# Products of the identity with itself in the rests of TensorE, in a two-model forward pass on one core

**Trace summary.** One profiled execution on the slowest core, in us unless ns is written; L12 is line 12 of the kernel. 1 busy time (PEld: TensorE's weight loads), 2 busy tenths in 40 slices (PEclk: granted clock), 3 DMA queues, 4 the chain that ended last, 5 costly groups with the idle time before them and its releaser, 6 DMA issues. The chain is left out here.

```text
span 4323.4 us, 45826 instructions
## 1 busy us (share of the span) xinstructions
PE 3779.5 (87%) x17243; PEld 2523.2 (58%) x17250; DVE 1707.9 (40%) x3694; ACT 639.9 (15%) x1578; POOL 1098.0 (25%) x1162
## 2 busy tenths in 40 slices
PE   7989999999978999999999997999776676766666
PEld 3455777744747888888999995465332222222222
DVE  2051231013730000000010104748778877877655
ACT  1121000013520000000000003143311111011011
POOL 0010000001500000000000000003577777777775
PEclk9999999999989999999999998989888888888888
DMA  3143675330019889888777764025999999999998
GB/s 112 51 166 118 233 253 190 102 136 0 20 59 269 306 293 311 306 308 295 260 256 251 255 233 140 25 101 205 351 411 401 420 419 413 418 417 415 418 417 354
DMA packets 548040, 1092.59 MB, mean 253 GB/s; under 512 B 37513, under 2 KB 335894, under 8 KB 547782
## 3 DMA queue, kind: packets, MB, share of 16 engines
q1 hardware_dynamic: 394714, 539.66, 36.9%
q0 software_dynamic: 150768, 546.25, 31.3%
q10 hardware_dynamic: 2428, 5.03, 0.3%
HBM read 1069.55 MB, written 21.30 MB: 252 GB/s over the span
## 5 line engine op out<-in xcount | busy, mean ns | idle before, releaser
L3280 PE MATMUL banks<-peer_ring,consts 128*128 128x512 f32 x1512 | 845.9, 719 | 366.0 <-DMA peer_ring<-in_peer_v_dram,peer_expert 366.0
L3280 PEld LDWEIGHTS banks<-peer_ring,consts 128*128 128x128 f32 x1512 | 338.6, 231 | 865.8 <-DMA peer_ring<-in_peer_v_dram,peer_expert 458.0
L3479 DVE SCALAR_TENSOR_TENSOR peer_ring<-peer_ring,banks 128x1024 f32<-128x1024 f32 x512 | 594.3, 1218 | 249.5 <-DMA peer_ring<-in_peer_u_dram,peer_expert 248.2
L3181 POOL DMA_INDIRECT peer_ring<-in_peer_u_dram,peer_expert x512 | 484.6, 946 | 526.1 <-POOLq L2806 345.1
L3181 POOL DMA_INDIRECT peer_ring<-in_peer_v_dram,peer_expert x512 | 489.5, 956 | 177.4 <-issue 144.1
L2028 DVE TENSOR_TENSOR experts_hid<-experts_gs,banks 128x128 f32<-128x128 f32 (+1 forms) x224 | 66.7, 298 | 1178.7 <-ACT experts_gs L1998 1178.7
L1905 PEld LDWEIGHTS banks<-rows_xt,experts_wg 128*128 128x128 f32 x3584 | 447.5, 192 | 46.6 <-issue 46.4
L1905 PE MATMUL banks<-rows_xt,experts_wg 128*128 128x128 f32 (+1 forms) x3584 | 463.2, 283 | 12.7 <-DMA experts_wu<-in_moe_w_up_dram 9.6
L1905 PE MATMUL banks<-rows_xt,experts_wu 128*128 128x128 f32 (+1 forms) x3584 | 461.5, 282 | 0.0
L1905 PEld LDWEIGHTS banks<-rows_xt,experts_wu 128*128 128x128 f32 x3584 | 441.5, 192 | 0.0
L406 PE MATMUL banks<-xT,proj_w 128*128 128x512 f32 (+1 forms) x672 | 296.8, 599 | 5.6 <-PEq L3624 3.9
(11 more groups left out here) (527 smaller groups left out, 3821.7 us busy)
## 6 DMA issues: line engine op xcount, KB each, us to landing
experts_wg<-in_moe_w_gate_dram SPq DMA_DIRECT2D x112, 1024.0 KB, 5.2
experts_wu<-in_moe_w_up_dram SPq DMA_DIRECT2D x112, 1024.0 KB, 7.7
experts_wd<-in_moe_w_down_dram SPq DMA_DIRECT2D x112, 1024.0 KB, 8.1
ada_w<-in_w_ada_dram SPq DMA_DIRECT2D x12, 2048.0 KB, 8.0
ffn_wg<-in_ffn_w_gate_dram SPq DMA_DIRECT2D x22, 1024.0 KB, 7.9
ffn_wu<-in_ffn_w_up_dram SPq DMA_DIRECT2D x22, 1024.0 KB, 10.5
ffn_wd<-in_ffn_w_down_dram SPq DMA_DIRECT2D x22, 1024.0 KB, 11.8
y_rows<-blank SPq DMA_DIRECT2D x1, 12288.0 KB, 41.4
```

Source lines behind the costliest of these rows:

```text
L3181: pool.indirect_dma_start(out=ring[:, slot_of(kind, n, b), :], out_offset=None, in_=tables[kind == "value"], in_offset=bass.IndirectOffset ...
L3280: last = nc.tensor.matmul(ps[bank + hf][:, :], diag[:, n % 2 * B + b, :], ring[:, slot_of("value", n, b), hf * 512:(hf + 1) * 512], start= ...
L3479: nc.vector.scalar_tensor_tensor(row, row, 1.0, rows_at, ALU.mult, ALU.mult, accum_out=acts[:, t % 2, at:at + 1]).then_inc(dotted[q].sem, 1)
```

**Timings so far.**

| what | value |
| --- | --- |
| time, median of 3 | 4326.87 us (4323.57 to 4329.72) |
| the profiled execution's own time | 4325.21 us |
| its span | 4323.4 us |
| PE busy | 3779.5 us (87%), 17243 instructions |
| DVE, ACT, POOL busy | 1707.9, 639.9, 1098.0 us |
| mean granted TensorE clock | 0.93 |
| HBM | 252 GB/s over the span |

**Computes.**

```python
# first_block, DEPTH = 2
h = x
h = h + retnet_gla_mixer(rms_norm(h, g), ...)        # projection, retention and gated attention, w_out
h = h + swiglu(rms_norm(h, g), w_gate, w_up, w_down)
h = h + hgrn2_mixer(rms_norm(h, g), ...)             # projection, gated attention, w_out
h = h + moe_swiglu(rms_norm(h, g), router, ...)      # top 2 of 8 experts
x = rms_norm(h, final_norm_g)
# second_block, DEPTH_2 = 1
h = rms_norm(x, g_mix) * (1 + scale1) + shift1
q_a, lat, k_r, iq, ik, iw, q_b, k_b, v_b, f_b = split(h @ w_in)
o_a = dsa_attention(...); o_b = forgetting_attention(...)
x = x + gate1 * (concat(rms_norm(o_a), rms_norm(o_b)) @ w_out)
x = x + gate2 * peer_ffn(rms_norm(x, g_ffn) * (1 + scale2) + shift2, ...)  # 128 rows of u and of v per token
return rms_norm(x, g_final)
```

**Modification.** A helper issues n products of the 128x128 identity with itself into the first 128 columns of a PSUM bank, with nothing waiting for them. It is called on TensorE at the head of the norm stage, in both gated stages (ahead of the second and third scores of the first pack), in the out stages, after the first transpose of the feed-forward stage, around the wait for the routing, in the norm of the second model, in the first eight pairs of the attention, ahead of the turns of the last block, and at the end of the first norm.

```diff
@@ -189,6 +189,12 @@
     eng.sem_inc(passed.sem, 1)
+
+
+def hold_clock(nc, bank, square, n):
+
+    for _ in range(n):
+        nc.tensor.matmul(bank[:, 0:P], square, square, start=True, stop=True)
 
@@ -253,6 +259,7 @@
             def _(pe):
+                hold_clock(nc, ps[7], ident, 22)
                 for t in range(TT):
@@ -1096,6 +1103,8 @@
                     for s in range(NS):
+                        if p == 0 and s in (1, 2):
+                            hold_clock(nc, ps[4], ident, 7)
                         score(p, s)
@@ -1270,6 +1279,7 @@
 
+                hold_clock(nc, ps[7], ident, 18)
                 turn(0)
@@ -1283,6 +1293,8 @@
                         router.products(pe, t)
+                else:
+                    hold_clock(nc, ps[1], ident, 8)
                 turn_norm(TT - 1)
@@ -1359,6 +1371,7 @@
                 nc.tensor.transpose(ps[7][:, 0:56], small[:, :], S.const("ident")[0:56, 0:56]).then_inc(turned.sem, 1)
+                hold_clock(nc, ps[0], S.const("ident"), 4)
                 pe.wait_ge(biased.sem, biased.at(1))
@@ -1939,8 +1952,10 @@
                 router.count(pe)
+                hold_clock(nc, ps[1], S.const("ident"), 9)
                 pe.wait_ge(routed.sem, routed.at(2))
                 n_a, n_b = A.units(pe), B.units(pe)
+                hold_clock(nc, ps[1], S.const("ident"), 7)
                 router.first_unit(pe, xn, A.bank0, A.turned)
@@ -2249,7 +2264,10 @@
 
+                pe.wait_ge(joined.sem, joined.at(1))
+                hold_clock(nc, ps[3], ident, 13)
                 turn(0)
+                hold_clock(nc, ps[3], ident, 9)
                 begin(0, 0, 2)
@@ -2833,6 +2851,8 @@
                                                  stop=True).then_inc(logits.sem, 1)
+                    if i < 8:
+                        hold_clock(nc, ps[7], ident, (6, 5, 2, 2, 2, 2, 2, 2)[i])
                     j = i - 1
@@ -3202,6 +3222,7 @@
                     n = n_turns(what, t)
+                    hold_clock(nc, ps[5], ident, {"mix": (9, 5, 5), "norm": (0, 3, 15), "rows": (10, 10, 10)}[what][t - 1])
                     pe.wait_ge(turned_out.sem, turned_out.at(n - 1))
@@ -3695,6 +3716,8 @@
                         last.then_inc(turned.sem, 1)
+                pe.wait_ge(own.sem, own.at(TT + 2))
+                hold_clock(nc, ps[0], ident, 12)
     for s, n in ((got_ident, 16), (got_small, n_small), (squares, TT), (inverse, TT), (roots, TT), (normed, TT),
```

**Outcome.** Faster: a run takes 0.62% less time than it did.

The kernel takes 4298.89 us (median of 4 runs, 4297.4 to 4302.7) against 4326.57 us for the kernel before on the same chip: 27.7 us less, a ratio of 0.9938 with a 95% interval of 0.9925 to 0.9951. The profiled execution took 4297.4 us, its span is 4295.6 us, and its mean granted clock is 0.945 (0.93 before).

A forecast was written before the change was run, and what follows sets the result against it. It took TensorE to be waiting on the norm chains of ScalarE and VectorE, or working at half clock after such rests. Savings of 24 us less a 4 us charge gave 20 us less: 4307 us, range 4294 to 4320 us.

The forecast's parts named there:

- The mechanism: Where the change acts, TensorE waits on ScalarE and VectorE norm chains or works just after such a rest at half clock.
- The attention: 9 us.: Attention, clock at 0.50 from 2824 to about 2858 us: full speed saves 9 us after ScalarE/VectorE exchange and added products.
- the cost term: In the attention, the added products were said to cost 2 to 3 us, already taken off its 9 us.
- The count of the products: Whole kernel: some 240 added products, 25 us at 105 ns each or 48 us at 200 ns, most falling into rests.
- The charge of 4 us: Whole kernel: 4 us charged for added products that stand ahead of ready work.
- The last block's turns, 2 us: Turns of the last block: a saving of 2 us, kept small because the gathers already run beside them.
- The gated stages and the first norm 1 us.: Gated stages and first norm: a saving of 1 us together.
- The out stages with the start of the feed-forward 4 us.: The two out stages with the start of the feed-forward: a saving of 4 us together.
- The norm stage 2 us: Norm stage: a saving of 2 us.
- The start of the experts 2 us: Start of the experts: a saving of 2 us.
- The second model's norm and first projections 4 us: Second model's norm and first projections: saves 4 us, half of about 8 us at low clock in and after the rest.
- The strongest way to the other side: Too few products to keep or raise the clock, a third of 48 us delaying work: 4343 us; slower by over 0.2%: 0.06.

**Why the prediction held, and which of its terms were off.**

The forecast was 4307 us (4294 to 4320), 20 us less than before; measured were 4298.89 us, 27.7 us less. The main cause of the measured outcome is TensorE's clock on the real work behind its rests. It is shown by the run in which every added product was cut from 128 to 8 columns, at the same place and in the same number: 4345.89 us, 47 us slower than the changed kernel, with the clock at 0.50 again in the norm stage and over the attention's pairs. Up to the last block's gathers the program's own products kept TensorE busy at the low clock for 134.5 us in the kernel before, 135 us in the 8-column one and 48 us in the changed kernel. Part of the 47 us is the added products themselves, which also take longer at the low clock.

- **The mechanism** (half the clock after a rest, work behind it at half speed) was right. The eight transposes that turn a 128-token tile in the last block take 1.97 us without the products ahead of them and 1.09 us with them.
- **"The attention: 9 us."** It brought 5.8 us in its scores and 0.7 us more up to its last sums. Holding the clock in the first pairs was right, and with the products of only the first two pairs the attention gained 8.4 us, close to the forecast. What was mis-sized is the cost term, "2 to 3 us" for the added products there. 46 instructions at about 106 ns are 4.9 us. The other twelve products cost 2.6 us and bought nothing. Leaving all 23 out lost 4.3 us of lead.
- **The count of the products.** The prediction took 105 ns for a product, by dividing 4 us by the 38 instructions of a stretch. A float32 product is two instructions (476 for 238 products), so all of them cost about 50 us at full clock and 95 us at half, twice what was said. The charge of 4 us for those ahead of ready work, besides the 2 to 3 us in the attention, was too low by what bounds it from above: with 8 columns and the clock low, the products cost 20.6 us against having none, 6.7 us of it over the attention's scores. What those outside the attention cost with the clock high was not measured by itself.
- **The last block's turns, 2 us, "since the gathers already run beside them".** This step failed. The lead grew by 4.4 us from the attention's last sums to the first query, and without these products it fell over the same stage, a swing of 6.8 us by the first value product that was still there at the last one. Gathers that run beside the turns don't set the end of this stage: by the program, the queries and the first sums wait for all the turns.
- **"The gated stages and the first norm 1 us."** At the end of the first norm and in the projection behind it the lead came to 4.1 us. Of this 0.8 us was there before the first added product, and 2.5 us came in the projection, whose first 5 us had run at half clock (the low stretch of the kernel before lasts from 29.1 to 39.4 us, the projection starts at 34.3). The rests of the two mixers brought about 1.5 and 0.6 us.
- **"The out stages with the start of the feed-forward 4 us."** They brought 3.9 us in the first model's first layer and 3.0 us in its second, to the end of the router's products.
- **"The norm stage 2 us"** brought 1.1 us. Its 22 products take 7.36 us and end just before the turns, which start 0.6 us later, counted from the stage's start, than they did before. **"The start of the experts 2 us"** brought 1.9 us.
- **"The second model's norm and first projections 4 us"** brought 2.2 us, and the projection behind it gave them back, because the clock fell in a rest of 3.95 us that it had passed nearly unharmed in the kernel before. Four other runs, with the products cut to 8 columns or left out in other places, gave back 2.2 to 3.5 us at the same place.
- **The strongest way to the other side**, products too few to hold the clock and a third of them ahead of real work, was put at 4343 us. The 8-column run built that case, and it took 4345.89 us. That the numbers agree is in part luck: the prediction took a third of 48 us, while the 476 narrow instructions at 216 ns are about 103 us, of which the loss of 20.6 us is a fifth.

So the forecast was 7.7 us short. The gated stages with the first norm were too small by over 4 us, the out stages by nearly 3, and the last block's turns by 2.4 us of lead, or nearly 5 us by the swing; the attention, the norm stage and the second model's norm were too large; and the overlooked doubling of the products' cost works against all of them. That the sum came out within the range is in part luck: terms missed to both sides.

Part of the 27.7 us depends on the execution. Four profiled executions with the same instructions up to the feed-forward led the kernel before by 9.5, 8.0, 7.2 and 3.3 us at its first down product, and the one shown as the kernel after is the best of them. The Trainium skill, page "TensorE: Matmul & The Clock Gate", section "What's actually happening", says that the point at which the clock changes isn't tied to the kernel's own start, so that one kernel shows a different number of slow matmuls from run to run. The traces agree, with those four leads. What is not settled is whether the changed kernel would repeat 4298.9 us beside the kernels with a part of the products left out: its own four times lie within 5.3 us, but they were not taken together with those, of which two spread over 11 and 14 us.

**What to carry to other kernels.**

Count the time that useful work spends at the low clock, not the low clock's whole time: summed over the trace's clock up to the last block's first value product, the low clock shrank from 218 to 89 us and the kernel by 28 us. TensorE rested in 84 of the 218 us. Put products where TensorE waits anyway (here 128 columns held the clock and 8 did not), and stop as soon as the real work holds it by itself: here eleven did it for the attention, and twelve more only cost 217 ns each. Count the instructions in the trace: each of these float32 products was two, while each float32 transpose was one. Profile more than one execution before you trust a stage's gain.

**What the runs showed of the hardware.**

- A busy engine is no proof of a held clock. With 44 instructions of 8 columns back to back for 9.52 us the clock stayed at 0.50; in the kernel before it stayed there over 34 us of the attention's small products, with TensorE busy all the time. With products of 128 columns in the first two pairs it stayed at 1.00 over the pairs behind them.
- The clock in the attention has two steady courses over the same real work: at 0.50 from 2810 to 2841 us without the products, and at 1.00 over the same pairs with eleven products at the entry. Entering high is not enough: without the products the clock is at 1.00 in the stretch from 2804 to 2808 us, where the scores begin, and falls all the same.
- The 8-column instruction at the low clock isn't cheap: 9.52 us / 44 = 216 ns, not shorter than the 167 ns (7.36 us / 44) of the 128-column one in the run where the clock rose on the way.
- The low clock's share overstates its price. The Trainium skill, page "TensorE: Matmul & The Clock Gate", section "Terms", puts the penalty at the throttled time times one minus the clock's ratio. By that, the 130 us that went would be worth 65 us; this is an estimate by that page, and the trace does not agree for this kernel: 27.7 us were measured. TensorE was busy with the program's own products in only 87 us of the 130, which halved are 43 us, and the products themselves cost some.
